# The last row block of a step's projection moved behind the scores (two-layer streaming encoder, first layer)

### What is the reference?

```python
h = _rmsnorm(x, norm_a[l])
q, k, v, g = jnp.split(h @ w_in_a[l], [A_QK, 2 * A_QK, 2 * A_QK + A_WIDTH], axis=-1)
q = _rope(q.reshape(b, s, 2 * A_HEADS, A_HEAD_DIM), pos)
k = _rope(k.reshape(b, s, 2 * A_HEADS, A_HEAD_DIM), pos)
...
s = jnp.einsum('bqhd,bkhd->bhqk', q, k) * (A_HEAD_DIM ** -0.5)
p = _masked_softmax(s, q_pos, k_pos).reshape(b, A_HEADS, 2, sq, -1)
a = p[:, :, 0] - lam * p[:, :, 1]
o = jnp.einsum('bhqk,bkhe->bqhe', a, v)
o = _rmsnorm(o, subln_a[l]) * (1.0 - lam_init)
x = x + (o.reshape(b, s, A_WIDTH) * jax.nn.silu(g)) @ w_out_a[l]
```

### What was edited?

The eighth row block of a step's projection is issued behind the scores instead of ahead of the first turn, in every step that has an older prompt tile (three matmuls). The second turn then follows that block. Steps that score the sample tile, or whose older tile is the sample tile, keep the order that they had.

```diff
                 turned_sample = mid and tile_of(c - 1) == SAMPLE
-                cut = KC - 1 if turned_sample else KC
+                cut = KC - 1 if turned_sample or (old and tile_of(c - 2) != SAMPLE) else KC
                 if proj:
                     project(c, range(first, cut))
...
                     scores(c - 1)
                 if fill and c == STEPS + 1:
                     turn("o", 1, 1)
-                if old and tile_of(c - 2) != SAMPLE:
+                early = old and turned_sample and tile_of(c - 2) != SAMPLE
+                if early:
                     turn_a(c - 2, 1)
                 if proj and cut < KC:
                     project(c, range(cut, KC))
-                if old and tile_of(c - 2) == SAMPLE:
+                if old and not early:
                     turn_a(c - 2, 1)
```

### What did one profiled run look like?

The page is one execution under the profiler, slowest core; times in us unless marked ns, Lnnn a source line. Parts: engine busy times, 40 slices in busy tenths (PEclk is TensorE's granted clock), DMA queues, the critical chain, the costliest instruction groups (busy, mean ns, idle before and its releaser), DMA issues. The chain is left out here.

```text
span 755.8 us, 11398 instructions; the slowest of 8 cores (614.1 to 758.0 us)
## 1 busy us (share of the span) xinstructions
PE 705.7 (93%) x3777; PEld 568.6 (75%) x3777; DVE 397.2 (53%) x978; ACT 327.9 (43%) x922; POOL 229.4 (30%) x481
## 2 busy tenths in 40 slices
PE   2899999999999999999999999898999969899974
PEld 2667878887878878878877887687888845588863
DVE  2577756756756756756756656755323222333311
ACT  3565544544545535535544544643222213344430
POOL 0345444434444444444444444311111122000000
PEclk9999999999999999999999999999999979999998
DMA  6942112111111121111112113256110089300010
GB/s 184 273 164 67 43 36 56 42 47 51 45 50 50 43 53 49 43 52 51 43 39 63 43 35 96 73 169 206 58 56 29 30 287 375 114 1 1 0 57 30
DMA packets 48776, 60.54 MB, mean 80 GB/s; under 512 B 5568, under 2 KB 30912, under 8 KB 48704
## 3 DMA queue, kind: packets, MB, share of 16 engines
q1 hardware_dynamic: 48416, 59.16, 25.2%
q10 hardware_dynamic: 288, 0.52, 0.2%
HBM read 53.74 MB, written 5.93 MB: 79 GB/s over the span
## 5 line engine op out<-in xcount | busy, mean ns | idle before, releaser
L111 PE MATMUL core_a_pj<-core_wide_h,core_a_store 128*128 128x512 f32 x504 | 210.7, 418 | 13.9 <-DVE core_wide_l L1265 13.9
L113 PE MATMUL core_a_pj<-core_wide_h,core_a_store 128*128 128x512 f32 x504 | 201.1, 399 | 0.0
L112 PE MATMUL core_a_pj<-core_wide_l,core_a_store 128*128 128x512 f32 x504 | 200.6, 398 | 0.0
L111 PEld LDWEIGHTS core_a_pj<-core_wide_h,core_a_store 128*128 128x128 f32 x504 | 96.4, 191 | 31.1 <-DVE core_a_store L1273 13.8
L113 PEld LDWEIGHTS core_a_pj<-core_wide_h,core_a_store 128*128 128x128 f32 x504 | 96.1, 191 | 22.8
L112 PEld LDWEIGHTS core_a_pj<-core_wide_l,core_a_store 128*128 128x128 f32 x504 | 96.7, 192 | 17.5
L1177 ACT ACTIVATE core_a_p<-core_a_sc,core_a_nmax 128x128 f32<-128x128 f32 (+6 forms) x112 | 76.9, 687 | 69.7 <-DVE core_a_nmax L1461 66.4
L1573 POOL TENSOR_TENSOR core_a_roped<-core_a_xcos,core_a_xsin 128x128 f32<-128x128 f32 x112 | 76.2, 699 | 99.9 <-DVE core_a_xsin L1517 99.9
L1163 ACT ACTIVATE core_a_aT<-core_a_tr 128x512 f32<-128x512 f32 (+2 forms) x80 | 37.5, 469 | 149.3 <-PE core_a_tr L726 149.3
L1461 DVE TENSOR_REDUCE core_a_nmax<-core_a_sc 128x1 f32<-128x128 f32 (+6 forms) x112 | 77.5, 692 | 3.8
L741 PE MATMUL core_a_o<-core_a_v,core_a_aT 128*128 128x128 f32 x448 | 62.5, 283 | 0.6 <-DVE core_a_og L1498 0.5
(11 more groups left out here) (185 smaller groups left out, 1108.2 us busy)
## 6 DMA issues: line engine op xcount, KB each, us to landing
raw<-in_w_in_a SPq DMA_DIRECT2D x62, 256.0 KB, 2.8
raw<-in_w_out_a SPq DMA_DIRECT2D x16, 256.0 KB, 3.3
core_own_w<-in_w_b SPq DMA_DIRECT2D x16, 256.0 KB, 7.3
core_w_out_b<-in_w_out_b SPq DMA_DIRECT2D x2, 2048.0 KB, 19.9
core_oin<-in_x SPq DMA_DIRECT2D x7, 512.0 KB, 6.6
scratch_o<-core_a_og SPq DMA_DIRECT2D x56, 64.0 KB, 1.5
core_oin<-scratch_o SPq DMA_DIRECT2D x7, 512.0 KB, 4.8
core_a_p<-in_x SPq DMA_DIRECT2D x7, 512.0 KB, 4.3
```

Source lines behind the costliest of these rows:

```text
L111: pe.matmul(out, stat[0], mov[0], start=first, stop=False)
L112: pe.matmul(out, stat[0], mov[1], start=False, stop=False)
L113: return pe.matmul(out, stat[1], mov[0], start=False, stop=last)
```

### How fast was the old version?

| | |
|---|---|
| time, median of 3 runs | 763.43 us (763.29 to 823.33) |
| profiled execution, own time | 760.25 us |
| spans of its cores 0 to 3 | 614.1, 668.5, 753.0, 755.8 us |
| spans of its cores 4 to 7 | 758.0, 754.3, 757.0, 755.7 us |
| core 4, 300 to 400 us (first layer): busy PE, DVE, ACT, POOL | 99.59, 61.97, 48.05, 41.44 us |
| core 4, same stretch: granted TensorE clock | 1.00 |

### What did the forecast say?

The prediction took TensorE to set the pace on the slowest cores in the first layer. Stalls of 2.8 us a head, less 0.2 for the covered wait, over 7.5 effective heads add about 20 us: 783 us, between 771 and 792.

### What happened to the run time?

New time over old: 1.0397, so slower.

The changed kernel took 797.4 us (median of 6 runs, 791.38 to 813.69) where the kernel before took 763.8 us; the ratio is 1.0397, 95% interval 1.0365 to 1.0430, some 30 us. (The median holds two disturbed executions, which the ratio leaves out.) The forecast was slower, 783 us, 771 to 792: the right direction, and too small a loss.

A forecast was written before the change was run, and what follows sets the result against it.

The forecast's parts named there:

- The loop of the largest tile: First layer, step scoring the largest tile: first turn to next first turn takes 11.1 us against 9.87, stalling TensorE 1.2 us.
- The three next tiles: First layer, the three tiles before the largest: the same loop sum gives estimated stalls of 0.7, 0.5 and 0.4 us.
- one late head's loss taken for every head: First layer, cores with eight tiles: 2.8 us a head, less 0.2, over 7.5 effective heads adds about 20 us.
- the covered wait: Second turn's wait for ScalarE's copy, once per head: 0.21 us, covered by the moved block, 1.7 us over 8 heads.
- the small ones, said to have slack: First layer, tiles smaller than the four largest: their steps have slack, so no stall was counted for them.

### Why the direction was right and the size too small

**The main cause, shown.** The change cost 30 us because VectorE works in a fixed order, and in it the rotation products and a weight split (1.4 us together) stand ahead of the maxima of the scores. The products wait for the step's whole projection. Once its last block lay behind the scores, VectorE waited about 0.9 us for it with finished scores in PSUM, and then did products and split. In the step of the largest tile the mask and the maxima so began 2.34 us after the scores' end instead of 0.10. Behind them runs the chain of maxima, exponentials, combined probabilities and split keys that TensorE's next first turn (the transposes of the probabilities) waits for. With TensorE's changed order kept and VectorE's alone edited so that the first maximum comes ahead of the products and the second ahead of the split, the kernel took 763.7 us, ratio 1.0012: all of the loss was gone. With only the weight split moved behind the maxima it took 770.2 us, and the first turn's wait behind the largest tile, the longest in a later head, fell by the 0.66 us that the split had occupied, from 0.96 to 0.30. The new VectorE order, with maxima, products and split, on the kernel before gave 766.0 us, so it is no gain of its own.

**VectorE's fixed order.** The scores were done at 468.08, and VectorE stood idle until the products could start at 469.08, though the maxima behind them had the scores that they needed. With the maxima first in the order, the mask started 0.11 us after the scores' end (436.50 to 436.61). The Trainium skill, PSUM — Partial Sum Buffer, section Engine vs sequencer instructions, states that VectorE's queue is strict FIFO. The trace agrees, with that microsecond of idleness.

**The loop of the largest tile: right.** From one first turn through VectorE's chain to the next it was forecast at 11.1 us, against the step's 9.87; measured 11.06, and part for part as summed (4.49 us from the first turn to the mask, 6.42 to the split keys, 0.15 to the next turn). The three next tiles were estimated to stall 0.7, 0.5 and 0.4 us; the intervals with their pauses grew by 0.82, 0.65 and 0.49.

**The step that failed: one late head's loss taken for every head, and counted 7.5 times.** The forecast gave each head a loss of 2.6 us (2.8 less the covered wait), counted the eight heads as 7.5 without a stated reason, and came to 20 us. On core 6, whose span grew by 29.8 us, the runs showed something else. A later head lost 3.15 us, as the four large tiles lost 2.87 and the small ones, said to have slack, 0.01 to 0.14 each: over 7.5 heads that is 4 us more than forecast. And the first head lost most of all: both kernels reach its tile 2 at the same time (46.2 and 46.3 us), and from there to its end the changed one lost 7.4 us, 5.2 more than in the same intervals of a later head. The next six heads lost 19.0 us (408.4 to 427.4), and the rest of the span, the last head in it, 3.3. With the block moved from the second head on only, the kernel took 783.6 us and that core's first head 69.0 us instead of 77.6: by the times, some 9 us of the loss were the first head's (6 to 12 within the two intervals). That this 783.6 nearly equals the 783 forecast with all eight heads changed is chance.

**Why the first head is dearer, as the trace has it.** There VectorE also splits the inputs of a coming tile into high and low parts, behind the maxima and ahead of the combined probabilities. Its rows for the step that scores tile 4 in the first head, changed kernel, core 6:

```profile
73.04 0.11 DVE L1460 MEMSET core_banks<- 64x64 f32 x1
...
75.91 1.22 DVE L1274 TENSOR_TENSOR core_a_store<-x_first,core_a_store 128x1024 fp32r<-128x1024 f32 x1 [0.93 <-ACT core_a_store L1033]
...
77.25 0.15 DVE L1476 RECIPROCAL core_a_rinv<-core_a_sums 128x2 f32<-128x2 f32 x1
...
78.72 0.27 DVE L1469 TENSOR_TENSOR core_a_keys<-core_banks,core_a_keys 128x128 fp32r<-128x128 f32 x1
```

The input split (1.22 us) and a wait of 0.93 us for ScalarE's half of it fill the time ahead of the reciprocal, so the chain from mask to split keys is 5.95 us (73.04 to 78.99) for a tile of only five key tiles. The next first turn waited 1.63 us:

```profile
79.14 0.63 PE L726 MATMUL core_banks<-core_ident,core_a_p 128*128 128x128 f32 x4 [1.63 <-DVE core_a_keys L1469]
```

The same tile in a later head, changed kernel, core 6, without an input split:

```profile
145.72 0.11 DVE L1460 MEMSET core_banks<- 64x64 f32 x1
...
148.62 0.17 DVE L1476 RECIPROCAL core_a_rinv<-core_a_sums 128x2 f32<-128x2 f32 x1 [0.95 <-ACT core_a_p L1178]
...
150.08 0.28 DVE L1469 TENSOR_TENSOR core_a_keys<-core_banks,core_a_keys 128x128 fp32r<-128x128 f32 x1
```

Here the chain is 4.64 us (145.72 to 150.36), 1.31 us shorter, and the next first turn waited 0.26 us, 1.37 us less. In the kernel before, the first head's chain for this tile was as long as after:

```profile
67.66 0.11 DVE L1459 MEMSET core_banks<- 64x64 f32 x1
...
70.53 1.23 DVE L1273 TENSOR_TENSOR core_a_store<-x_first,core_a_store 128x1024 fp32r<-128x1024 f32 x1 [0.93 <-ACT core_a_store L1032]
...
73.33 0.28 DVE L1468 TENSOR_TENSOR core_a_keys<-core_banks,core_a_keys 128x128 fp32r<-128x128 f32 x1
```

That is 5.95 us too (67.66 to 73.61), and the next first turn, at 73.98, waited for nothing: the loop's slack had hidden the input split. The forecast read the chain in a late head and carried it to all. That the input split makes the first head dearer is read from these rows; no run moved it alone. With the maxima put first it stayed where it was, and even so no first turn of the first head waited from 50 us on.

**The gain that was forecast: right, and buried.** The second turn's wait of 0.21 us a head for ScalarE's copy, which the moved block was to cover, is indeed covered: with VectorE's order mended, the interval that had held it took 9.19 us instead of 9.42. Other intervals grew a little, and of the whole head 0.12 us was left (67.94 instead of 68.06). Over the whole kernel the difference was not measurable (0.9993 to 1.0032).

**Busy time hid the loss.** Core 6 over three later heads, before and then after (stretch, its us, busy us and count of PE, PEld, DVE, ACT and POOL, granted clock, DMA share, GB/s):

```profile
98.30:302.60 204.30, 203.68 (x1166) 164.94 (x1165) 128.66 (x336) 98.89 (x301) 85.09 (x168) 1.00 0.15 42
```

```profile
105.90:319.60 213.70, 206.99 (x1165) 163.33 (x1164) 128.35 (x337) 99.05 (x301) 85.03 (x168) 1.00 0.15 40
```

The stretch grew by 9.4 us with the same work; the busy time of the matmuls grew with it by 3.3, since their modelled ends reach into the pauses (the last projection matmul ahead of a pause is drawn 0.39 us long, where within the run the next one starts after 0.23), while that of the weight loads fell from 81% to 76% of the stretch. The Trainium skill, Perfetto Trace Analysis, section Identifying the Most-Contended Engine, names the busy share of weight loads, beside the share of peak matmul rate, and not the busy share of matmuls, as the measure of TensorE's room. This trace agrees: the matmuls' share fell by under 3 points, from 99.7% to 96.9%, the weight loads' by over 4.

### What carries over to other kernels?

When work is moved on the engine that sets the pace, follow what it produces: whoever waits for it stands in a fixed order too, and everything behind it in that order moves along, needed or not. Close the loop from one hand-over to the next and compare it with the step; a move that helps the one engine may need its partner's order changed in the same edit. Sum the loop for the first round as well, with the work that only the first round has, before the number of rounds is multiplied.

### What was not expected of the hardware?

One block of projection set between the scores and the transposes was expected to cost about 0.1 us a step. With VectorE's order mended it cost at most half of that: three of the eight intervals of a later head were 0.04 to 0.05 us longer than before, four were within 0.02 us, and the eighth, with the covered wait, was 0.23 us shorter.
